# Value products in two 64-column halves, sums over keys by VectorE additions and one product, head rounding on ScalarE

### What is the reference?

```python
s = jnp.einsum('bqhgd,bkhd->bhgqk', qi, k, preferred_element_type=jnp.float32) * scale
p = jax.nn.softmax(s, axis=-1)
return jnp.einsum('bhgqk,bkhe->bqhge', p.astype(v.dtype), v)
...
out = jnp.concatenate([mla_out, fnet_out, gqa_out], axis=-1) @ w_out
...
x = x + gate2 * ((jax.nn.silu(h @ w_gate) * (h @ w_up)) @ w_down)
```

### What was edited?

A head's key steps become ten: one of 128 context queries and nine pairs of 1024 latent queries. The exponential of a pair is one ScalarE instruction over two banks, into one of six buffers. The two value products of a pair write partitions 0 to 63 and 64 to 127 of the same bank, with 64 value columns each. VectorE adds the nine exponential tiles of a head in fp32 (eight additions over 128x1024), and a product with a matrix of ones, again in two halves, makes the sums. The context step keeps its column of ones. The roundings of the next head's queries and keys (`highs`) go from VectorE to ScalarE, the maxima are read as three banks of 384 columns, and the order of TensorE's work is written out. Some semaphores are merged.

```diff
-STEPS, MAX_TILES, GROUPS = 19, 9, 3
+STEPS, MAX_TILES = 10, 8
+PAIRS, ADDS, VALUES = KT - 1, KT - 2, 2 * (KT - 1)
+PAIR_BUFS = 6
+OUT_BANK, MAX_BANK, MAX_W = 4, 5, 384
...
+                def exp_pair(y, half, i, first):
                     act.wait_ge(s_mm, y * STEPS + i + 1)
+                    if i > PAIR_BUFS:
+                        act.wait_ge(pv_mm, y * VALUES + 2 * (i - PAIR_BUFS))
+                        act.wait_ge(sum_add, y * ADDS + max(1, i - PAIR_BUFS - 1))
...
+                    nc.scalar.activation(p_pair(half, i), s_pair(i), ACT.Exp).then_inc(exp_done, 1)
...
+                def sum_pair(y):
+                    act.wait_ge(sum_mm, y + 1)
+                    act.wait_ge(sum_stored, y * 32)
+                    nc.scalar.activation(sum_n[:, :], ps[:, OUT_BANK, :], ACT.Copy).then_inc(sum_out, 1)
+                def highs(y, p, mla, first):
...
+                    nc.scalar.activation(qh[:, :], q[:, :], ACT.Copy).then_inc(q_high, 1)
...
+                    nc.scalar.activation(kh[:, :], k[:, :], ACT.Copy).then_inc(k_high, 1)
...
+                def add_pair(y, half, i, first=False):
+                    dve.wait_ge(exp_done, y * STEPS + i + 1)
...
+                    nc.vector.tensor_tensor(p_acc[:, half, :], one, p_pair(half, i), ALU.add).then_inc(sum_add, 1)
...
-                        if more:
-                            highs(y + 1, p + half, half == 1)
-                        ada_sums(p, half, 0, 3)
-                        for t in range(MAX_TILES if more else 0):
-                            max_tile(y + 1, t)
-                        ada_sums(p, half, 3, DK)
+                        for i in range(5, STEPS):
+                            if not opens:
+                                add_pair(y - 1, 1 - half, i)
+                        ada_add(p - 1 + half, 1 - half)
+                        ada_sums(p, half, 0, 2)
+                        for t in range(MAX_TILES):
+                            if more:
+                                max_tile(y + 1, t)
+                            if t == 1:
+                                add_pair(y, half, 2, opens)
+                            if t == 2:
+                                add_pair(y, half, 3)
+                            if t == 5:
+                                add_pair(y, half, 4)
+                        ada_sums(p, half, 2, DK)
...
-                    nc.tensor.matmul(ps[0:VD + 1, GROUP_BANK[j], 0:w], (gv if half else mv)[:, kt, 0:VD + 1],
-                                     p_t[:, (half * STEPS + i) % 2, 0:w], start=(i in (0, 9, STEPS - 1)),
-                                     stop=(i + 1 in GROUP_END)).then_inc(pv_mm, 1)
+                    for i in range(3 * group + 1, 3 * group + 4):
+                        pe.wait_ge(exp_done, y * STEPS + i + 1)
+                        for j in range(2):
+                            nc.tensor.matmul(ps[VD * j:VD * (j + 1), OUT_BANK, :], v[:, i, 0:VD],
+                                             p_pair(half, i)[:, 512 * j:512 * (j + 1)], start=(i == 1),
+                                             stop=(i == PAIRS)).then_inc(pv_mm, 1)
+                def pair_sums(y, half):
+                    pe.wait_ge(out_done, y + 1)
+                    pe.wait_ge(sum_add, (y + 1) * ADDS)
+                    for j in range(2):
+                        ins = nc.tensor.matmul(ps[VD * j:VD * (j + 1), OUT_BANK, :], ones[:, 0:VD],
+                                               p_acc[:, half, 512 * j:512 * (j + 1)], start=True, stop=True)
+                    ins.then_inc(sum_mm, 1)
...
+                        score(0)
+                        score(1)
+                        values_ctx(y, p, half, opens)
+                        if not opens:
+                            values(y - 1, 1 - half, 2)
+                        if ada:
+                            ada_turn(*before)
+                        score(2)
+                        score(3)
+                        most(0)
+                        if not opens:
+                            pair_sums(y - 1, 1 - half)
+                        most(1)
+                        score(4)
+                        most(2)
+                        values(y, half, 0, opens)
+                        most(3)
+                        score(5)
+                        most(4)
+                        score(6)
+                        most(5)
+                        score(7)
+                        most(6)
+                        score(8)
+                        most(7)
+                        values(y, half, 1)
+                        if more:
+                            max_rows(y + 1)
+                        score(9)
```

More of the change, by code:

```diff
@@ L12 @@
 AX_X = mybir.AxisListType.X
+AX_XY = mybir.AxisListType.XY
 P = 128
@@ L475, in build, with s_pair, p_pair @@
         ps_flat = ps.rearrange("p b n -> p (b n)")
-        def s_bank(y_odd, i):
-            return ps[:, (y_odd * STEPS + i) % 2, :]
-        max_at = 3 * 512
+        def s_pair(i):
+            return ps_flat[:, 2 * 512 * (i % 2):2 * 512 * (i % 2) + 2 * 512]
+        def p_pair(half, i):
+            b = buf_of(half, i)
+            return p_rest[:, b - 1, :] if b else p_first[:, :]
+        max_at = MAX_BANK * 512
         def raw_of(r):
@@ L724, in load_qk_gqa, with load_v @@
                         sp.dma_start(kst_g[64 * half:64 * half + 64, :], s_gk[p // 3]).then_inc(kg_loaded, 16)
-                def load_v(hh, dst, src, loaded):
+                def load_v(hh):
+                    half = hh % 2
+                    dst, loaded = (gv, vg_loaded) if half else (mv, vm_loaded)
+                    src = HEADS + hh // 2 // 3 if half else hh // 2
                     if hh >= 2:
-                        sp.wait_ge(pv_mm, (l * NHEADS + hh - 1) * STEPS)
+                        sp.wait_ge(pvc_mm, l * NHEADS + hh - 1)
+                        sp.wait_ge(pv_mm, (l * NHEADS + hh - 1) * VALUES)
@@ new lines, in store_out, with store_sum @@
+                def store_out(hh):
+                    sp.wait_ge(out_done, l * NHEADS + hh + 1)
+                    settle(sp)
+                    row, half = row_of(hh), hh % 2
+                    for j in range(2):
+                        sp.dma_start(s_o[row * VD:(row + 1) * VD, CTX + 512 * j:CTX + 512 * (j + 1)],
+                                     o_n[VD * j:VD * (j + 1), half, :]).then_inc(out_stored[half], 16)
+                def store_sum(hh):
+                    sp.wait_ge(sum_out, l * NHEADS + hh + 1)
+                    settle(sp)
+                    row = row_of(hh)
+                    for j in range(2):
+                        sp.dma_start(s_sum[row:row + 1, CTX + 512 * j:CTX + 512 * (j + 1)],
+                                     sum_n[VD * j:VD * j + 1, :]).then_inc(sum_stored, 16)
@@ L764, in _ @@
                     load_unit(U_OUT + m, w_out_v[l, :, :, m * P:(m + 1) * P], P)
-                for p in range(HEADS):
-                    load_v(2 * p + 1, gv, HEADS + p // 3, vg_loaded)
+                for hh in range(NHEADS):
+                    p, half = divmod(hh, 2)
                     if p + 1 < HEADS:
[L768 to L779, removed]
-                        load_ada(p + 1, 0)
-                    store_o(2 * p + 1, 0)
+                        (load_qk_gqa if half else load_qk_mla)(p + 1)
+                    if not half:
+                        load_ada(p, 1)
+                    elif p + 1 < HEADS:
+                        load_ada(p + 1, 0)
+                    store_ctx(hh)
+                    if hh:
+                        store_out(hh - 1)
+                    if hh + 1 < NHEADS:
+                        load_v(hh + 1)
+                    if hh:
+                        store_sum(hh - 1)
                 def load_mix(i):
@@ L798, in _ @@
                     load_mix(i)
-                store_o(2 * HEADS - 1, 1)
-                store_o(2 * HEADS - 1, 2)
+                store_out(NHEADS - 1)
+                store_sum(NHEADS - 1)
                 for i in range(2):
-                    sp.wait_ge(o_stored[i], (l + 1) * (NHEADS * GROUPS // 2 * 32))
+                    sp.wait_ge(out_stored[i], (l + 1) * HEADS * 32)
+                sp.wait_ge(ctx_stored, (l + 1) * NHEADS * 32)
+                sp.wait_ge(sum_stored, (l + 1) * NHEADS * 32)
                 settle(sp)
@@ L1205, in _, with exp_ctx @@
                 r_store(R_NORMED - 1)
-                def exp_step(y, half, i):
-                    act.wait_ge(s_mm, y * STEPS + i + 1)
[L1210 to L1221, removed]
+                def exp_ctx(y, first):
+                    act.wait_ge(s_mm, y * STEPS + 1)
+                    if not first:
+                        act.wait_ge(pvc_mm, y)
+                    nc.scalar.activation(p_c[:, :], s_pair(0)[:, 0:CTX], ACT.Exp).then_inc(exp_done, 1)
@@ new lines, in exp_pair @@
+                def exp_pair(y, half, i, first):
+                    act.wait_ge(s_mm, y * STEPS + i + 1)
```

(192 more changed lines are left out.)

92 lines of the change are left out of this document (44 added, 48 removed).

### What does the profiler show before the change?

How to read it: one execution, slowest core, us unless ns; L and a number is a source line. 1 busy time by engine, 2 the same in 40 slices (tenths; PEclk the granted TensorE clock), 3 DMA queues, 4 the chain that set the end, 5 groups by cost and what they waited for, 6 DMA issues and landing times. The chain is left out here.

```text
span 3619.6 us, 47533 instructions
## 1 busy us (share of the span) xinstructions
PE 3431.4 (95%) x17816; PEld 2962.2 (82%) x17816; DVE 1742.1 (48%) x2892; ACT 736.7 (20%) x1335; POOL 788.4 (22%) x430
## 2 busy tenths in 40 slices
PE   7898899998999999999989988999898999999998
PEld 5887555557889999999988875555588999999998
DVE  7436366653365555555564364333235343334433
ACT  4212333332210000000032133433413000000001
POOL 1311111121232232323122111111221323223220
PEclk9998899998999999999999998999999999999999
DMA  5434434222122222222213434212120111111111
GB/s 190 135 106 120 130 103 124 86 56 86 44 79 66 69 71 64 64 75 63 64 43 125 129 117 96 54 40 59 54 81 25 46 41 46 35 46 45 36 35 52
DMA packets 306210, 271.25 MB, mean 75 GB/s; under 512 B 65778, under 2 KB 268292, under 8 KB 306100
## 3 DMA queue, kind: packets, MB, share of 16 engines
q1 hardware_dynamic: 277248, 234.28, 22.3%
q10 hardware_dynamic: 28852, 35.49, 2.7%
HBM read 221.81 MB, written 48.02 MB: 75 GB/s over the span
## 5 line engine op out<-in xcount | busy, mean ns | idle before, releaser
L1782 PE MATMUL ps<-h_hi,w_hi 128*128 128x384 f32 (+1 forms) x3072 | 1063.7, 346 | 49.7 <-DVE h_lo L1389 32.0
L1783 PE MATMUL ps<-h_lo,w_hi 128*128 128x384 f32 (+1 forms) x3072 | 1041.3, 339 | 0.0
L1784 PE MATMUL ps<-h_hi,w_lo 128*128 128x384 f32 (+1 forms) x3072 | 1040.1, 339 | 0.0
L1782 PEld LDWEIGHTS ps<-h_hi,w_hi 128*128 128x128 f32 (+1 forms) x3072 | 580.7, 189 | 69.5 <-issue 30.4
L1783 PEld LDWEIGHTS ps<-h_lo,w_hi 128*128 128x128 f32 (+1 forms) x3072 | 580.9, 189 | 11.7 <-issue 1.3
L1784 PEld LDWEIGHTS ps<-h_hi,w_lo 128*128 128x128 f32 (+1 forms) x3072 | 580.3, 189 | 3.2
L1703 DVE SCALAR_TENSOR_TENSOR x<-ps,lmod,x 128x384 f32<-128x384 f32 (+2 forms) x768 | 369.5, 513 | 332.9 <-PE ps L1784 332.8
L1606 DVE TENSOR_REDUCE neg_max<-ps 128x1 f32<-128x1152 f32 (+1 forms) x216 | 266.8, 1239 | 274.4 <-PE ps L2095 265.0
L1741 DVE TENSOR_TENSOR wk<-ps,wk 128x384 f32<-128x384 f32 x132 | 73.6, 557 | 670.3 <-PE ps L1784 666.0
L1279 ACT ACTIVATE wk<-ps 128x384 f32<-128x384 f32 x132 | 64.7, 492 | 1479.6 <-PE ps L1784 1460.6
L1211 ACT ACTIVATE p_t<-ps 128x512 f32<-128x512 f32 (+1 forms) x456 | 264.5, 580 | 483.6 <-PE ps L1784 257.6
(11 more groups left out here) (257 smaller groups left out, 4161.3 us busy)
## 6 DMA issues: line engine op xcount, KB each, us to landing
w_stage<-in_w_ffn_gate SPq DMA_DIRECT2D x44, 512.0 KB, 3.8
w_stage<-in_w_ffn_up SPq DMA_DIRECT2D x44, 512.0 KB, 3.8
w_stage<-in_w_ffn_down SPq DMA_DIRECT2D x44, 512.0 KB, 3.3
f_buf<-in_w_ada SPq DMA_DIRECT2D x176, 128.0 KB, 2.1
ada_buf<-in_w_ada SPq DMA_DIRECT2D x36, 512.0 KB, 6.5
s_in<-ev_p ACTq DMA_DIRECT2D x66, 192.0 KB, 2.0
w_stage<-in_w_in SPq DMA_DIRECT2D x24, 512.0 KB, 3.8
ada_w<-in_w_ada SPq DMA_DIRECT2D x4, 2048.0 KB, 17.8
```

The lines of the kernel that those rows point to most:

```text
L1782: nc.tensor.matmul(out, wh, xh, start=first, stop=False)
L1783: nc.tensor.matmul(out, wh, xl, start=False, stop=False)
L1784: return nc.tensor.matmul(out, wl, xh, start=False, stop=last)
```

### How fast was the old version?

| what | us |
|---|---|
| median time of three runs | 3616.26 |
| span of the profiled execution | 3619.6 |
| TensorE busy over the span | 3431.4 (95%) |
| VectorE busy over the span | 1742.1 (48%) |
| ScalarE busy over the span | 736.7 (20%) |
| first layer's attention: start of its first value product | 405.3 |
| first layer's attention: end of its last value product | 821.9 |
| second layer's attention: its last value product of a GQA head | starts at 2601.7 |

### Faster or slower?

Run time stayed within half a per cent, up by 0.26%.

The kernel with the change took 3629.48 us (median of seven runs, 3624.46 to 3631.3); the kernel before took 3618.85 us beside it. The ratio is 1.0026 (95% interval 1.0015 to 1.0037): slower by about a quarter of a per cent, where 3573 us was forecast.

The account below looks back on a forecast made before the run. TensorE sets the pace in attention, VectorE becomes the bound in nine heads with modulation; 60 us gained, less 14 and 3, gives 43 us, so 3573 us, 8 times in 10 between 3530 and 3608.

Parts of the forecast that it names:

- the price of these heads: Nine heads with modulation: about 1.5 us lost each, 14 us in all, from durations of VectorE's operations plus waits between maxima.
- The value products: Attention of both layers: two 64-column products into halves of a bank overlap; TensorE would save about 5 us of a head.
- drain: Value products of a head: 0.43 us in each of three groups, beside 9 x 0.86 us, 9.1 us together.
- What a head without modulation keeps: Three heads of layer one, twelve of layer two: about 4 us each after stalls on the maxima's single buffer, 60 us.
- The heads with modulation: Nine heads: VectorE's work over 32 us, some 36 us with waits between maxima, so VectorE becomes the bound.
- later ends of the stages: Ends of the stages come later and cost 3 us, taken off the gain.
- The strongest way to a slower kernel: Value-product halves run one after the other, 15.5 us again, with sum product and VectorE's chain on top: 3650 us.

### Why was the prediction wrong?

The direction was wrong: 3573 us was forecast and 3629.48 us measured, against 3618.85 us before. The main cause is a collision between VectorE and GpSimd. In the first layer's heads with modulation sums, the five late additions of the key sums fell into the same time as GpSimd's subtractions for the low parts of the next head's queries and keys. They took 11.1 us instead of 6.2 us, and TensorE waited for them. The step that failed is the price of these heads, a loss of 1.5 us each: it was added up from durations that operations had elsewhere, without this wait, and 5.4 us were measured. With those subtractions narrowed to 64 columns the kernel took 3586.02 us, and with all of them kept but the movable ones run later 3598.29 us, both faster than before the change.

- **The value products.** The forecast held that two products of 64 columns into the two halves of a bank overlap. They do: three key tiles pass in 2.73 us, 0.91 us a tile, against 1.72 us for two products in turn at the 0.86 us that one took before. The Trainium skill, page "TensorEngine Tiling (Array Packing)", section "Key Properties", says that different tiles of the array can load weights and multiply in parallel; this trace agrees, with those 0.91 us. The forecast had counted 9.1 us for a head's nine tiles, with an estimated 0.43 us of drain in each of three groups; three groups at 2.73 us are 8.2 us, so the drain is some 0.15 us. TensorE's busy time of a second-layer pair of heads fell by 10.7 us, 5.3 us a head, where about 5 us were forecast.
- **What a head without modulation keeps.** Forecast was 4 us a head after stalls, 60 us in fifteen heads; measured were 3.2 us a head over the first three heads of the first layer and 2.3 us over eleven of the second, 35 us in all. The next rows show TensorE in a pair of second-layer heads of the kernel after, first by windows (busy us of TensorE, weight loads, VectorE, ScalarE, GpSimd; granted clock; DMA share; GB/s), then by waits (L2200 is the product for a maximum).

```profile
2485.60:2548.50 62.90, 56.26 (x249) 32.12 (x248) 40.47 (x35) 28.82 (x34) 11.10 (x4) 1.00 0.17 40
```

```profile
PE ps L2200 <- DVE neg_max L1668: 3.0, 6, 0.7
PE ps L2200 <- DVE neg_max L1671: 1.3, 2, 0.6
PE ps L2148 <- ACT p_rest L1249: 0.8, 1, 0.8
PE ps L1870 <- ACT mq_hi L1287: 0.5, 1, 0.5
PE ps L2196 <- POOL ga L963: 0.5, 1, 0.5
```

  TensorE is idle 6.6 of 62.9 us; in the same pair before the change it was idle 1.2 of 68.1 us. So half of what TensorE saved came back as waits, two thirds of them for the maxima in their single buffer. The forecast had named that wait and put it too low. The last of the eleven second-layer intervals even lost 1.6 us (36.2 us after, 34.6 us before), while the other ten gained 2.7 us each. There GpSimd splits weights into high and low parts, and two additions beside its subtractions took 2.98 and 3.25 us, which reads as the collision once more; no run tests it there.
- **The heads with modulation.** The forecast made VectorE the bound there and priced it by adding up durations of operations, at a loss of 1.5 us a head. VectorE did become the bound, but the loss was 5.4 us: over eight such heads, from 35.7 to 41.1 us each. This is the step that failed: an addition was priced at 1.15 us from a subtraction elsewhere in the trace, with no look at what GpSimd does at that moment. Alone an addition takes 1.22 us; beside a GpSimd subtraction it took up to 3.8 us. In the second layer the late additions are over before these subtractions begin (2521.8 and 2524.3 us in one head), and there they keep their 1.22 us. The Trainium skill, page "SBUF — State Buffer", section "Who interferes with whom", says that a VectorE instruction with two SBUF inputs contends with a GpSimd instruction that reads SBUF, and that the later one is fully blocked. The trace agrees: an addition that began at 590.26 us ended at 594.04 us, 1.07 us after the subtraction beside it. The page also says that a reduction does not contend, and that agrees too: beside a GpSimd subtraction, with the subtractions moved, a maximum kept its 1.36 us.
- **Volume alone.** With the subtractions narrowed, so without the collision, these heads take 36.0 us. That is the 36 us that the forecast had added up for VectorE, so its sum of durations was right as far as it went. The forecast set it against 34.7 us, the mean of the first layer's heads; but the heads with modulation took 35.7 us before the change. So the 14 us of loss that it took for volume is about 2 us over eight heads.
- **The clock.** TensorE's granted clock was 0.91 over the eight slow heads and 1.00 over the same heads before. The windows, before and then after:

```profile
506.00:792.00 286.00, 281.44 (x1085) 159.52 (x1084) 190.44 (x233) 109.13 (x189) 47.41 (x16) 1.00 0.34 96
```

```profile
497.10:826.00 328.90, 257.90 (x1117) 152.67 (x1116) 286.54 (x281) 115.73 (x133) 55.93 (x16) 0.91 0.28 80
```

  Right after a wait of 6.74 us the granted clock was 0.50 from 597 to 602 us, the lower level of 1.2 GHz, and a group of three maximum products took 1.27 us in the record; later in the head, with TensorE at work again, the clock was 1.00, the upper level of 2.4 GHz, and a group took 0.80 us. With the subtractions narrowed the longest such wait was 1.9 us and the clock over the eight heads 0.98. The lower clock cost little of the time: VectorE's waits for these products were 39.0 us over the eight heads, and 36.3 us with the subtractions narrowed, so the difference is 2.7 of 41.2 us. It reads as a consequence of the waits, not as the cause.
- **The sum.** Forecast were 60 us gained in heads without modulation, 14 us lost in heads with it and 3 us lost at later ends of the stages, 43 us faster. Measured between heads: 35.2 us gained and 42.9 us lost; all the rest of the span grew by 1.0 us. Replacing the 5.4 us a head by the 0.2 us without collision turns the loss of the eight heads into about 2 us, and the kernel into one about 1% faster. The kernel with the subtractions narrowed measured that, a ratio of 0.990 to the kernel before, and the one with some of them moved 0.9935. Even then the forecast's gain in the one kind of head would have been 25 us too high and its loss in the other 12 us too high, errors that partly cancel.

The strongest way to a slower kernel that the forecast named, halves that run in turn, did not occur. Two things were not tried: roundings left on VectorE, which would change when GpSimd starts its subtractions, and a second buffer for the maxima, for which this kernel has no free PSUM bank.

### What carries over to other kernels?

Before an elementwise operation on two SBUF tiles is moved to VectorE, look in the trace for what GpSimd does at the place where it will land, and not only at the operation's own duration. Where both engines have such work, put GpSimd's beside VectorE operations that read PSUM: here that alone, with the same work, was worth 0.9% of the kernel (3629.48 to 3598.29 us). And where a queue in order is the bound of a stage, putting an item first that has to wait for another engine can lengthen the stage: with the modulation's addition ahead of the five others VectorE idled 2.93 us for it in a head, and the kernel took 3656.74 us.

### What was not expected of the hardware?

An addition over 1024 fp32 columns took 1.22 us alone and 3.78 us when it began 1.15 us after a GpSimd subtraction that lasted 3.86 us; the subtractions too grew, from means of 2.66 and 2.91 us in the second layer to 3.21 and 3.86 us. Multiply-adds with two SBUF inputs (0.70 us each alone) were held in the same way, 3.96 us for two, and so were additions of only 64 columns, 5.42 us for two. A maximum from PSUM beside GpSimd kept its 1.36 us.
